# A two-block transformer on one core: router scored by token tile, the mixture's flag read ahead of it, x normed between the cuts of the weights' halves

## What was changed

At the start, the gains of the first norm are loaded second on their queue, each tile of x has a semaphore of its own, and VectorE norms the first tile before it cuts the weights' first half; the second half follows the tile's columns. At the router, each tile's scores are multiplied right behind its columns, with both halves of the router's weights side by side; the choice runs once for both tiles; the first expert's gather reads the float32 residual directly, into two banks; the shares are computed beside it. The flag is loaded into the engines' registers behind the router, and only the branch of the second pass waits for the first pass. The loads of the second block's first step wait for the ring slots that they overwrite. After the mixture, the first tile is normed ahead of the cuts, as at the start. The last scatter uses a bank pair of its own.

```diff
-        def over(name, shape, offset):
-            return nc.alloc_sbuf_tensor_at(name, shape, F32R, offset=offset)
-        HH = over("tokens_hi", [P, NT, D], at_z)
-        HL = over("tokens_lo", [P, NT, D], at_z + 4 * NT * D)
-        SEL_R = over("gather", [P, 2, NT, P], at_z + 8 * NT * D)
+        def over(name, shape, offset, dt=F32R):
+            return nc.alloc_sbuf_tensor_at(name, shape, dt, offset=offset)
+        SEL_R = over("gather", [P, 2, NT, P], at_z + 8 * NT * D, F32)
...
         def load_step(s, srcs):
             for u in range(2):
                 at(Y, s_lo, 2 * s - 1 + u)
+                if s == STEP["half", 0, 0]:
+                    Y.wait_ge(passes[0]["lo"], max(p for p in range(len(PIECES)) if p % RAW_RING in (8 + 2 * u, 9 + 2 * u)) + 1)
                 for dst, src in srcs[2 * u:2 * u + 2]:
                     Y.dma_start(dst, src).then_inc(s_ld[u], 16)
...
-            load_experts(passes[0], A["moe_w_gu"][0], A["moe_w_down"][0])
+            load_experts(passes[0], A["moe_w_gu"][0], A["moe_w_down"][0], range(RAW_RING))
+        def sync_engine_experts():
+            load_experts(passes[0], A["moe_w_gu"][0], A["moe_w_down"][0], range(RAW_RING, len(PIECES)))
...
             load_small(s_const, ident[:, :], C["ident"])
+            load_rows(A["emb_ln_g"], A["emb_ln_b"])
             load_small(s_const, cmask[:, :, :], C["causal"])
...
-            load_rows(A["emb_ln_g"], A["emb_ln_b"])
...
+        def tensor_scores(t):
+            T.wait_ge(s_moe_rt, 1)
+            for k in range(KT):
+                if k % 4 == 0:
+                    T.wait_ge(s_xlo, 4 * TURN["ln1", 1] + 2 * t + k // 4 + 1)
+                w = rhl[:, k, :, :].rearrange("p a e -> p (a e)")
+                T.matmul(bank[2 + t][:, 0:2 * EXPERTS], xh[:, k, t * P:(t + 1) * P], w, start=k == 0, stop=False)
+                i = T.matmul(bank[2 + t][:, 0:2 * EXPERTS], xl[:, k, t * P:(t + 1) * P], w, start=False, stop=k == KT - 1)
+            i.then_inc(s_moe_sc, 1)
         def tensor_route():
-            T.wait_ge(s_moe_rt, 1)
-            for t in range(NT):
-                for k in range(KT):
-                    i = three(bank[7][:, t * 8:(t + 1) * 8], (xh[:, k, :], xl[:, k, :]), (rh[:, k, :], rl[:, k, :]), t, k == 0, k == KT - 1)
-            i.then_inc(s_moe_sc, 1)
             T.wait_ge(s_moe_ch, 1)
-            T.matmul(bank[7][:, 0:8], before, chose[:, 0, :], start=True, stop=True)
-            T.matmul(bank[7][:, 8:16], ones, chose[:, 0, :], start=True, stop=False)
-            T.matmul(bank[7][:, 8:16], before, chose[:, 1, :], start=False, stop=True)
-            T.matmul(bank[7][:, 16:24], ones, chose[:, 0, :], start=True, stop=False)
-            T.matmul(bank[7][:, 16:24], ones, chose[:, 1, :], start=False, stop=True).then_inc(s_moe_rk, 1)
-            T.wait_ge(s_moe_go, 1)
+            T.matmul(bank[7][:, 0:16], before, chosen, start=True, stop=True)
+            T.matmul(bank[7][:, 16:32], ones, chosen, start=True, stop=True).then_inc(s_moe_rk, 1)
...
+        def gather_bank(e, h):
+            return bank[6] if (e, h) == (0, 1) else bank[7]
+        def sum_bank(e, t):
+            return 0 if (e, t) == (EXPERTS - 1, 1) else 4
+        def tensor_gather(q, e, h):
+            j = e % 2
+            T.wait_ge(q["sel"], e + 1)
+            at(T, q["gs"], e)
+            if e > 0:
+                T.wait_ge(q["xlo"], 2 * e + h)
+            for kk in range(4):
+                ks = slice((4 * h + kk) * P, (4 * h + kk + 1) * P)
+                for t in range(NT):
+                    i = T.matmul(gather_bank(e, h)[:, kk * P:(kk + 1) * P], H[:, t, ks], SEL_R[:, j, t, :], start=t == 0, stop=t == 1)
+            i.then_inc(q["ga"], 1)
...
+                b = sum_bank(e, t)
+                if b:
+                    at(T, q["ua"], 2 * e + t)
+                else:
+                    T.wait_ge(q["si"], 2 * STRETCHES)
...
-            for h in range(2):
-                gather(0, h)
+            if not begun:
+                for h in range(2):
+                    gather(0, h)
             choice(0, 0)
...
+            T.wait_ge(s_const, 80)
+            turn_residual("emb", 0)
             T.wait_ge(s_crow, 64)
-            T.wait_ge(s_const, 80)
             T.transpose(bank[0][:, 0:56], G[0:56, 0, 0:P], ident[0:56, 0:56]).then_inc(s_cols_t, 1)
-            turn_residual("emb", 0)
...
             for t in range(NT):
                 turn_residual(("ln1", 1), t)
-            T.wait_ge(s_xlo, 4 * TURN["ln1", 1] + 4)
+                tensor_scores(t)
             tensor_route()
-            tensor_experts(passes[0])
+            for h in range(2):
+                tensor_gather(passes[0], 0, h)
+            T.wait_ge(s_moe_go, 1)
...
+        def vector_cut_router():
             V.wait_ge(s_router, 64)
...
+            settle(V.tensor_copy(rhl[:, :, 0, :], rw[:, :, :]))
+            V.tensor_tensor(rhl[:, :, 1, :], rw[:, :, :], rhl[:, :, 0, :].bitcast(F32), ALU.subtract).then_inc(s_moe_rt, 1)
...
+        def vector_route(q):
+            L, top, idx, num = (lg[:, 2 * j:2 * j + 2, :] for j in range(4))
+            for p in range(2):
+                lo_piece(q, p)
+            for t in range(NT):
+                V.wait_ge(s_moe_sc, t + 1)
+                i = V.tensor_reduce(L[:, t, :], bank[2 + t][:, 0:2 * EXPERTS].rearrange("p (a e) -> p e a", a=2), AX.X, ALU.add)
+            settle(i)
+            for t in range(NT):
+                i = V.max(top[:, t, :], L[:, t, :])
+            settle(i)
+            for t in range(NT):
+                i = V.max_index(idx[:, t, :].bitcast(U32), top[:, t, :], L[:, t, :])
+            settle(i)
+            settle(V.tensor_copy(num, idx.bitcast(U32)))
+            all_ = [P, NT, EXPERTS]
+            for j, x in enumerate((first_choice, second_choice)):
+                i = V.tensor_tensor(x, iota[:, :].unsqueeze(1).to_broadcast(all_), num[:, :, j:j + 1].to_broadcast(all_), ALU.is_equal)
+            settle(i)
+            V.tensor_tensor(chose, first_choice, second_choice, ALU.add).then_inc(s_moe_ch, 1)
+            V.tensor_tensor(share[:, 0, :], top[:, :, 1], top[:, :, 0], ALU.subtract).then_inc(s_moe_e, 1)
             V.wait_ge(s_moe_rk, 1)
-            V.tensor_copy(ranks, bank[7][:, 0:16])
-            settle(V.tensor_copy(total, bank[7][:, 16:24]))
+            V.tensor_copy(counts, bank[7][:, 16:32])
+            settle(V.tensor_copy(ranks, bank[7][:, 0:16]))
+            settle(V.tensor_tensor(rank[:, 1, :], rank[:, 1, :], counts[:, 0:8], ALU.add))
+            vector_choose(q, 0)
+            settle(V.tensor_tensor(total, counts[:, 0:8], counts[:, 8:16], ALU.add))
             settle(V.tensor_reduce(many, total, AX.X, ALU.max))
             settle(V.tensor_scalar(many, many, P + 0.5, None, ALU.is_gt))
-            V.tensor_copy(flag[:, :], many).then_inc(s_moe_go, 1)
+            V.tensor_copy(flag[:, :], many)
+            V.wait_ge(s_moe_x, 1)
+            settle(V.tensor_scalar(share[:, 2, :], share[:, 1, :], 1.0, None, ALU.add))
+            settle(V.reciprocal(share[:, 3, :], share[:, 2, :]))
+            settle(V.tensor_tensor(share[:, 4, :], share[:, 1, :], share[:, 3, :], ALU.mult))
+            for j, x in enumerate((first_choice, second_choice)):
+                i = V.tensor_tensor(x, x, share[:, 3 + j, :].unsqueeze(2).to_broadcast(all_), ALU.mult)
+            settle(i)
+            V.tensor_tensor(g8, first_choice, second_choice, ALU.add).then_inc(s_moe_go, 1)
...
 
-            choose(0, 0)
-            for p in range(3):
-                lo_piece(p)
+            if not begun:
+                choose(0, 0)
+            for p in range(begun, 3):
+                lo_piece(q, p)
             for h in range(2):
                 cut_gathered(0, h)
             keep_choice(0, 0)
+            if begun:
+                for t in range(NT):
+                    i = V.tensor_scalar(U[:, t, :], H[:, t, :], ALPHA, None, ALU.mult)
...
-            lo_cut(0)
-            V.wait_ge(s_cols_t, 1)
-            settle(V.tensor_copy(cols[:, :], bank[0][:, 0:56]))
-            for l in range(DEPTH):
-                own = cols[:, ROW_OWN + l:ROW_OWN + l + 1]
-                settle(V.tensor_scalar(own, own, 1.0 - lambda_init(l), None, ALU.mult))
-            V.wait_ge(s_x, 32)
-            for t in range(NT):
+            for t in range(NT):
+                V.wait_ge(s_x[t], 16)
                 for m in range(2):
                     settle(V.bn_stats(st[:, t, m, :], U[:, t, m * CH:(m + 1) * CH]))
                 vector_norm("emb", t)
                 if t == 0:
+                    lo_cut(0, (0,))
                     lo_tile("emb", 0)
+                    lo_cut(0, (1,))
+                    V.wait_ge(s_cols_t, 1)
+                    settle(V.tensor_copy(cols[:, :], bank[0][:, 0:56]))
+                    for l in range(DEPTH):
+                        own = cols[:, ROW_OWN + l:ROW_OWN + l + 1]
```

(141 more changed lines are left out.)

49 lines of the change are left out of this document (21 added, 28 removed).

## What the kernel has to compute

```python
def first_block(x, mem, ...):
    h = layer_norm(x, emb_ln_g, emb_ln_b)
    for l in range(DEPTH):
        mix = hybrid_mixer(h, w_in[l], ...)
        h = layer_norm(ALPHA * h + mix, ln_g[l, 0], ln_b[l, 0])
        xa = memory_cross_attention(h, mem, ...)
        h = layer_norm(ALPHA * h + xa, ln_g[l, 1], ln_b[l, 1])
        if l % 2 == 0:
            f = swiglu(h, ffn_w_gu[l // 2], ffn_w_down[l // 2])
        else:
            f = moe_swiglu(h, moe_router[l // 2], moe_w_gu[l // 2], moe_w_down[l // 2])
        h = layer_norm(ALPHA * h + f, ln_g[l, 2], ln_b[l, 2])
    return h

def second_block(x, ...):
    for layer in range(DEPTH):
        x = x + 0.5 * swiglu_2(rmsnorm(x, norm_g[layer, 0]), ...)
        x = x + hybrid_mixer_2(rmsnorm(x, norm_g[layer, 1]), ...)
        x = x + 0.5 * swiglu_2(rmsnorm(x, norm_g[layer, 2]), ...)
    return x
```

## Where the time went without the edit

| | before |
|---|---|
| median of 3 runs | 3114.02 us (3112.15 to 3138.29) |
| profiled execution, its own time | 3117.62 us |
| its span in the profile | 3116.3 us |
| TensorE busy | 2920.8 us, 94% |
| VectorE busy | 2066.5 us, 66% |
| ScalarE busy | 1561.7 us, 50% |
| mean DMA rate | 202 GB/s |

### One profiled run, no edit

The page is one execution under the profiler, slowest core; times in us unless marked ns, Lnnn a source line. Parts: engine busy times, 40 slices in busy tenths (PEclk is TensorE's granted clock), DMA queues, the critical chain, the costliest instruction groups (busy, mean ns, idle before and its releaser), DMA issues. The chain is left out here.

```text
span 3116.3 us, 36476 instructions
## 1 busy us (share of the span) xinstructions
PE 2920.8 (94%) x13923; PEld 2408.5 (77%) x13923; DVE 2066.5 (66%) x2742; ACT 1561.7 (50%) x1944; POOL 128.8 (4%) x139
## 2 busy tenths in 40 slices
PE   6999899899997999999999879999899999999899
PEld 5777778777776888888888658877678788867787
DVE  4777554567746888988889654586654544775544
ACT  2453343245334777777777543435444443355433
POOL 2000000110000000000000000010000000100000
PEclk9999999999997999999999989999999999999999
DMA  7425355453444999999999556543355555432563
GB/s 194 158 82 197 112 193 187 130 188 107 160 174 163 348 332 358 364 355 336 332 370 359 188 178 200 163 159 106 115 183 182 185 180 189 150 131 87 168 197 122
DMA packets 302404, 629.48 MB, mean 202 GB/s; under 512 B 19768, under 2 KB 136560, under 8 KB 302224
## 3 DMA queue, kind: packets, MB, share of 16 engines
q1 hardware_dynamic: 281952, 553.52, 51.0%
q10 hardware_dynamic: 15248, 58.72, 5.5%
q0 software_dynamic: 5024, 14.82, 2.2%
HBM read 625.94 MB, written 1.05 MB: 201 GB/s over the span
## 5 line engine op out<-in xcount | busy, mean ns | idle before, releaser
L557 PE MATMUL bank<-w_hi,xT_hi 128*128 128x512 f32 (+2 forms) x2544 | 1008.4, 396 | 74.4 <-DVE w_lo L1190 22.4
L559 PE MATMUL bank<-w_hi,xT_lo 128*128 128x512 f32 (+2 forms) x2544 | 985.8, 388 | 0.0
L558 PE MATMUL bank<-w_lo,xT_hi 128*128 128x512 f32 (+2 forms) x2544 | 984.8, 387 | 0.0
L1190 DVE TENSOR_TENSOR w_lo<-raw_gu,w_hi 128x2048 fp32r<-128x2048 f32 (+1 forms) x266 | 595.5, 2264 | 255.1 <-ACT w_hi L1977 254.2
L1977 ACT CAST w_hi<-raw_gu 128x2048 fp32r<-128x2048 f32 (+1 forms) x266 | 495.7, 1889 | 478.4 <-DMA raw_gu<-in_w_in 143.6
L557 PEld LDWEIGHTS bank<-w_hi,xT_hi 128*128 128x128 f32 x2544 | 484.3, 190 | 185.0 <-issue 51.6
L559 PEld LDWEIGHTS bank<-w_hi,xT_lo 128*128 128x128 f32 x2544 | 483.2, 190 | 99.1
L558 PEld LDWEIGHTS bank<-w_lo,xT_hi 128*128 128x128 f32 x2544 | 484.8, 191 | 91.1 <-issue 1.0
L1654 DVE TENSOR_TENSOR down_lo<-raw_down,down_hi 128x2048 fp32r<-128x2048 f32 x55 | 126.1, 2293 | 311.6 <-ACT down_hi L2168 311.6
L2168 ACT CAST down_hi<-raw_down 128x2048 fp32r<-128x2048 f32 x55 | 104.9, 1908 | 242.2 <-PE bank L728 242.2
L1744 DVE TENSOR_TENSOR w_lo<-gates,w_hi 128x1024 fp32r<-128x1024 f32 (+1 forms) x150 | 168.8, 1170 | 1.0 <-ACT w_hi L2211 0.8
(11 more groups left out here) (352 smaller groups left out, 3969.2 us busy)
## 6 DMA issues: line engine op xcount, KB each, us to landing
raw_gu<-in_w_in SPq DMA_DIRECT2D x168, 512.0 KB, 4.6
raw_down<-in_ffn_w_down ACTq DMA_DIRECT2D x55, 1024.0 KB, 5.0
raw_gu<-in_moe_w_gu SPq DMA_DIRECT2D x90, 512.0 KB, 7.2
raw_gu<-in_ffn_w_gate SPq DMA_DIRECT2D x88, 512.0 KB, 4.3
raw_gu<-in_ffn_w_up SPq DMA_DIRECT2D x88, 512.0 KB, 5.6
gates<-in_moe_w_gu SPq DMA_DIRECT2D x82, 512.0 KB, 6.4
gates<-in_moe_w_down SPq DMA_DIRECT2D x66, 512.0 KB, 6.0
raw_gu<-in_moe_w_down SPq DMA_DIRECT2D x48, 512.0 KB, 5.9
```

The lines of the kernel that those rows point to most:

```text
L557: T.matmul(acc, ah[:, tok], bh, start=start, stop=False)
L558: T.matmul(acc, ah[:, tok], bl, start=False, stop=False)
L559: return T.matmul(acc, al[:, tok], bh, start=False, stop=stop)
L1190: V.tensor_tensor(wl[:, par, 4 * u:4 * u + 4, 0:width], rawg[:, 4 * u:4 * u + 4, 0:width], wh[:, par, 4 * u:4 * u + 4, 0:width].bitcast(F3 ...
```

## Forecast, written ahead of the run

TensorE was taken to bind the kernel, so only its idle stretches could give time: start 7, router 15 and end of the mixture 12 sum to 34 us from 3114, about 3081 us, range 3068 to 3096.

## Timing with the edit

Run time went down by 1.3%.

| | before | after |
|---|---|---|
| median (4 runs each) | 3126.15 us (3112.15 to 3144.0) | 3079.96 us (3073.54 to 3103.54) |
| ratio | | 0.9866, 95% interval 0.9821 to 0.9911 |
| profiled execution, its own time | 3117.62 us | 3073.54 us |
| its span | 3116.3 us | 3072.2 us |
| TensorE busy | 2920.8 us | 2912.0 us |

A forecast was written before the change was run, and what follows sets the result against it.

The forecast's parts named there:

- the start: First norm ahead of the weight cuts: about 10 us avoidable before the first weight matmul, of which 7 us remain.
- the router: From the last column cut to the first scatter cut: 34 us become about 19, a gain of 15.
- the end of the mixture: Behind the last add: first weight matmul 15 us sooner, 3 given back for the second tile's later norm, 12 net.
- The forecast's own stretch: Router, last column cut at 950.68 to first scatter cut at 984.85: 34 us before, about 19 forecast.
- The read of the flag: In the router's chain: every engine's read moves there and costs some 2 us, included in the 19 us.
- the slow matmuls behind an idle stretch: Matmuls behind an idle stretch run slowly at first, before and after the change alike; no size given.
- The gather: At the router: half as many matmuls, now in float32, taken as the same time.
- The way by which it would have been slower: Flag read stalls every engine ahead of the experts, code after the branch comes late: about 3122 us; slower given 0.04.

## Review

### Why the prediction was right

The forecast, 3081 us, was met by the measured median, 3079.96. It took three gains from 3114 us: the start 7 us, the router 15, the end of the mixture 12, together 34 (which leaves 3080; the forecast stands 1 us above its own sum). That the time was met to 1 us is in part luck: in this comparison the kernel before had a median of 3126.15 us, 12 above the 3114 that the sum started from, and the gain was 42 us by the ratio of the times (28 to 56 by its interval) instead of 34. The two profiles differ by 44.1 us, 10 more than forecast, and 6.7 of these 10 lie at the router.

The main cause of the outcome is as forecast: TensorE stood idle in three places, and 35.3 of the 44.1 us between the profiled spans are idle time of TensorE that is gone. It went at the start (7.8 us), at the router (10.5) and at the end of the mixture (18.0). With the router's part alone left, 22.2 us of the 44.1 remained in the profile, so by the profile the router is half of it. The times leave that size open: their ratio was 0.9956, interval 0.9917 to 0.9996, which is a gain of 1 to 26 us.

- The router was forecast at 15 us and brought 21.7, the largest miss: 18.8 from the last residual add to the first scatter cut (41.8 to 23.0 us), and 2.9 in the experts' stage behind it. The forecast's own stretch, from the last column cut to the first scatter cut, was to shrink from 34.2 to 19 us; it took 15.2. Scoring takes 2.9 us after the second tile's columns instead of 11.0, as 16 narrow matmuls follow instead of 48; the choice 1.6 instead of 7.0; the step from the choice to the gather 2.2 instead of 4.0; gather and cuts 6.9 instead of 10.2. In its own stage 10.5 of the 18.8 us are idle time of TensorE; the rest is fewer and faster matmuls.
- Two terms of the router's sum were mis-sized. The read of the flag was priced at 2 us: VectorE stood only 0.63 us between the routing's last instruction and the next cut, and with the mixture's end put back, its late read of the flag included, the way from the residual add to the scatter cut took 22.8 us against 23.0. And the forecast took the slow matmuls behind an idle stretch as the same either way: the clock came back sooner, during the first gather (0.91 from 952 to 954 us) instead of in the first expert's pieces (0.55 over the first 5.15 us of the experts before), which is worth some 2.3 of the 2.9 us in the experts' stage (an estimate: 0.45 x 5.15).
- The clock has a share in the router's gain. Extra matmuls in the old waits, with nothing else changed, raised the clock from 0.56 to 0.76 and made the two stages 6.4 us shorter in the profile (3.9 and 2.5), though not the time (ratio 1.0006, interval 0.9969 to 1.0044). The rest of the 21.7 us is put down to the shorter chain, of which the runs show apart only the 2.9 us of the next point.
- Scoring the first tile ahead is worth 2.9 us of the router's gain: with its scores moved behind the second norm, the way from the residual add to the scatter cut took 25.9 us instead of 23.0.
- The gather was taken as the same time with half as many matmuls in float32. That held: the trace lists each float32 matmul as two, so it shows 256 of 128 columns in all, before and after; one half gather of a later expert, 16 such rows, took 1.90 us before and 1.95 after.
- The end was forecast at 15 us sooner for the first matmul, and 3 given back. It came 17.1 us sooner, counted from the last add, and 2.1 us came from the last scatter's own banks (8.0 us from the sums' cut to the end of the last add in every kernel with the shared banks, 5.9 to 6.2 with their own); behind it 3.8 us were given back within 210 us, and 1.4 to 2.6 after that. The 3.8 go with the later norm of the second tile, as forecast: with only the order of cuts and norm put back, these 210 us took 208.0 instead of 212.8. The net was about 13 (2.1 + 17.1 - 3.8 - 1.4 to 2.6). Putting only that order back cost 6.8 us at the first weight matmul and 2.0 at the later point; the early flag and the early loads, which no run parts, carry 11.3.
- The start was forecast at 7. The profile shows 9.7, but with the time at half clock taken off it is about 5.4, an estimate over four profiles with either start, and TensorE's idle time in the stage is 5.6 us less by the means of the same profiles: the second tile's norm and the next cuts follow on VectorE, as was said, and leave less than was thought.
- The way by which it would have been slower, engines stalled by the flag and the code behind the branch (3122 us), came only as 3.08 us on VectorE behind the last add, inside a stretch that still shrank by 17.1.

### What to carry to other kernels

Where one engine holds most of the span, list the stretches in which it stands idle, and shorten the chain in each by what does not need the last input: score the tile that is there, load the branch's flag when it is known, fetch the weights while the last pieces run. Price the clock with it: over the router's waits and narrow matmuls before, it was 0.56 of full, and behind them still 0.55 for the first 5.15 us of the experts. And compare stages with their granted clock, not single spans: here an estimated 5.4 us of gain at the start looked like 9.7.

### What the runs showed of the hardware

- TensorE's clock fell from 2.4 to 1.2 GHz within a stream of narrow matmuls. In the kernel before with extra matmuls, 128x8 products ran without a gap from 967.57 us on, behind an idle stretch of 0.99 us. They were 0.11 us apart up to 969.0 us and 0.21 us apart for the 7.4 us after it; the clock came back while matmuls of 512 columns ran (0.50 at 977 us, 1.00 from 980 us). The Trainium skill, "TensorE: Matmul & The Clock Gate", section "HAM oscillation — how this bites in real kernels", puts such falls down to gaps between matmuls. The idle stretch of 0.99 us may have its part in the fall; that the clock then stayed low through 7.4 us without a gap goes further than that section.
- With the same code in a stage, one profile had the clock at 0.69 over 100 us and another at 0.97. That stage took 23 us longer (864.7 against 841.3), more than the end of the mixture gained.
- Behind the last add VectorE stood 3.08 us at the branch, though the trace shows nothing that it waited for and the flag had been read ahead of the experts. In these 3.08 us two transfers of the queues that carry instructions ran, 0.02 MB in all; for which engine is not shown. The Trainium skill, "Runtime: NRT & Kernel Launch", section "Instruction fetch mechanics", says that a taken branch out of the loaded stretch of code has to fetch its target first. The trace agrees with such a wait of 3.08 us, but no run took the branch away, so that it is this wait is not shown.
